# Weight matrices of five experts converted to bfloat16 in DRAM during mixing, in an encoder block with 16 experts

**Profiler page.** One profiled execution on the slowest core, in us unless ns is written; L12 is line 12 of the kernel. 1 busy time (PEld: TensorE's weight loads), 2 busy tenths in 40 slices (PEclk: granted clock), 3 DMA queues, 4 the chain that ended last, 5 costly groups with the idle time before them and its releaser, 6 DMA issues.

```text
span 3043.7 us, 28629 instructions; the slowest of 8 cores (3025.1 to 3043.7 us)
## 1 busy us (share of the span) xinstructions
PE 2002.2 (66%) x9160; PEld 897.1 (29%) x9160; DVE 1234.3 (41%) x1524; ACT 805.1 (26%) x1263; POOL 659.0 (22%) x577
## 2 busy tenths in 40 slices
PE   3758777783758877774000988788788783656655
PEld 1323333331323333332000444334343331222221
DVE  2466543332466633334998221111111110444444
ACT  2302133333311223333000221111111111444444
POOL 1000000000000000001100556565565561122222
PEclk9879988886979988887555999899899897777777
DMA  8130022115112012223400899999999996122221
GB/s 165 49 51 5 0 70 61 48 65 124 56 20 44 1 30 68 70 70 126 136 0 14 231 295 270 284 291 264 288 291 266 292 271 128 63 85 87 78 94 50
DMA packets 109394, 373.02 MB, mean 123 GB/s; under 512 B 10944, under 2 KB 15808, under 8 KB 109248
## 3 DMA queue, kind: packets, MB, share of 16 engines
q1 hardware_dynamic: 85344, 300.07, 31.1%
q0 software_dynamic: 23904, 71.12, 13.2%
HBM read 316.43 MB, written 75.50 MB: 129 GB/s over the span
## 4 chain that ended last, share of the span: by engine, by line
PE 32%; DMA 26%; DVE 20%; ACT 9%; issue 7%; POOL 6%; DVEq 0%; ACTq 0%; POOLq 0%; SPq 0%
PE ps L372 13%; DMA stage<-w_exp_gate 11%; DMA stage<-w_exp_down 6%; PE ps L407 5%; DMA stage<-w_exp_up 5%; PE ps L468 4%; DVE ti L943 2%; DVE affT L945 2%; POOL we L273 2%; DVE tv L941 2%; DMA WA<-w_in 2%; PE ps L453 2%; POOL st L345 2%; DVE e L1000 1%; PE ps L539 1%
## 5 line engine op out<-in xcount | busy, mean ns | idle before, releaser
L273 POOL CAST we<-stage 128x2048 bf16<-128x2048 f32 x192 | 374.5, 1952 | 841.0 <-DMA stage<-w_exp_gate 709.8
L372 PE MATMUL ps<-hT,WA 128*128 128x512 bf16 x1792 | 428.7, 399 | 61.4 <-POOLq L205 32.1
L407 PE MATMUL ps<-vpad,dg 128*128 128x512 bf16 x992 | 235.1, 400 | 102.4 <-DVE dg L845 102.4
L372 PEld LDWEIGHTS ps<-hT,WA 128*128 128x128 bf16 x1792 | 181.1, 102 | 295.8 <-issue 106.8
L520 PE MATMUL ps<-xgT,we 128*128 128x512 bf16 x1024 | 244.8, 382 | 4.4 <-POOL we L273 3.4
L539 PE MATMUL ps<-we,hidT 128*128 128x512 bf16 x1024 | 244.4, 397 | 1.7 <-DVE hidT L967 1.5
L525 PE MATMUL ps<-xgT,we 128*128 128x512 bf16 x1024 | 241.9, 379 | 0.0
L967 DVE TENSOR_TENSOR hidT<-ps,sge 128x512 bf16<-128x512 f32 x128 | 88.6, 692 | 360.4 <-PE ps L525 340.9
L568 PE MATMUL ps<-Wpg,h3T 128*128 128x512 bf16 x512 | 176.5, 507 | 39.3 <-DVE pT L990 39.3
L468 PE MATMUL ps<-Wout,mg 128*128 128x512 bf16 x512 | 163.5, 495 | 19.3 <-DVE mg L919 19.3
L696 ACT ACTIVATE sge<-ps 128x512 f32<-128x512 f32 x128 | 76.4, 597 | 365.1 <-PE ps L520 359.3
(11 more groups left out here) (144 smaller groups left out, 2619.5 us busy)
## 6 DMA issues: line engine op xcount, KB each, us to landing
stage<-w_exp_gate SPq DMA_DIRECT2D x64, 1024.0 KB
stage<-w_exp_up SPq DMA_DIRECT2D x64, 1024.0 KB
stage<-w_exp_down SPq DMA_DIRECT2D x64, 1024.0 KB
xtA<-x SPq DMA_DIRECT2D x40, 512.0 KB, 5.4
acc_scr<-x1t SPq DMA_DIRECT2D x32, 512.0 KB, 2.7
x<-acc_scr SPq DMA_DIRECT2D x32, 512.0 KB, 4.2
out<-ot SPq DMA_DIRECT2D x32, 512.0 KB, 3.0
xtC<-x SPq DMA_DIRECT2D x24, 512.0 KB, 5.4
```

The lines of the kernel that those rows point to most:

```text
L273: e.tensor_copy(out=WE[ex % 2][c // 4][:, 2 * (c % 4):2 * (c % 4) + 2, :], in_=stage[ch % NST][:]).then_inc(sem["wc"], 1)
L372: r = e.matmul(psf(bank), lhsT=W[:, k, c0:c0 + 128], rhs=hT[:, k, b * 512:(b + 1) * 512], start=(k == 0), stop=(k == 7))
L407: r = e.matmul(psf(Q % 4), lhsT=dg[Q % 2][:, k, :], rhs=vpad[:, i, b * 512 + k: b * 512 + k + 512], start=(k == 0), stop=(k == 30))
```

**Timings so far.**

| | us |
|---|---|
| median of 3 runs | 3047.28 (3045.01 to 3048.25) |
| the profiled execution, its own time | 3045.33 |
| its span on the slowest core (core 1) | 3043.7 |
| spans of the other cores | 3025.1 to 3042.7 |
| TensorE busy | 2002.2 (66%) |
| VectorE busy | 1234.3 (41%) |
| ScalarE busy | 805.1 (26%) |
| GpSimd busy | 659.0 (22%) |
| moved by DMA | 373.02 MB; HBM read 316.43 MB, written 75.50 MB |

**Task.**

```python
for i in range(DEPTH):                         # DEPTH = 1
    h = rms_norm(x, norm1_g[i])
    z = h @ w_in[i]                            # 1024 -> 3584
    gates = sigmoid(z[..., c3:] + b_gate[i])
    y_conv = conformer_conv(...)               # GLU, depthwise conv of 31, layer norm, swish, 512 -> 1024
    y_pool = multiscale_pool(...)              # means over 2/4/8/16 tokens, then 128 -> 256 by group
    merged = gates[..., :D] * y_conv + gates[..., D:] * y_pool
    x = x + merged @ w_out[i]
    x = x + expert_choice_ffn(rms_norm(x, norm2_g[i]), ...)
    g = sigmoid(rms_norm(x, norm3_g[i]) @ w_ple_gate[i] + b_ple_gate[i])
    x = x + g * rms_norm(p[i] @ w_ple[i], ple_norm_g[i])
return rms_norm(x, final_g)

def expert_choice_ffn(h, w_router, w_gate, w_up, w_down):      # 16 experts, 256 tokens each per sequence
    aff = softmax(h @ w_router)
    top_val, top_idx = top_k(swapaxes(aff, 1, 2), 256)
    xg = h[top_idx]
    hid = silu(xg @ w_gate) * (xg @ w_up)      # each expert: three 1024 x 1024 matrices, float32 in DRAM
    ye = (hid @ w_down) * top_val
    return zeros.at[top_idx].add(ye)
```

**Modification.** Fifteen matrices (gate, up and down of experts 2, 5, 8, 11 and 14) are copied from float32 to bfloat16, DRAM to DRAM, by GpSimd's DMA queue, two transfers each, issued in the stages of mixing. In the expert stage SyncE loads these experts' matrices straight into WE, each when the expert two before has finished with that buffer, and GpSimd has no casts for them. The other eleven experts keep the staging buffers and the casts.

```diff
--- before.py
+++ after.py
@@ -29,10 +29,13 @@
 NF = 5
 NST = 4
 
+CONV = (2, 5, 8, 11, 14)
+DIRECT = tuple(ex for ex in range(16) if ex not in CONV)
+
 
 DMA_SEMS = (["su", "sw"] + ["xld%d" % i for i in range(NXT)]
             + ["wa", "wrest", "xc0", "xc1", "xc2", "xc3", "x1s0", "x1s1", "h2s0", "h2s1"]
-            + ["wl%d" % i for i in range(NST)] + ["xg0", "xg1", "sc0", "sc1", "sc2", "sc3", "wf"]
+            + ["wl%d" % i for i in range(NST)] + ["wcv", "wb0", "wb1", "wb2"] + ["xg0", "xg1", "sc0", "sc1", "sc2", "sc3", "wf"]
             + ["%s%d" % (n, i) for n in ("fx", "fp", "fo") for i in range(NF)])
 
 OP_SEMS = ["bar", "setup",
@@ -83,6 +86,14 @@
     H2 = dram("h2_scr", [TOK, D], BF16, "Internal")
     ACC = dram("acc_scr", [TOK, D], F32, "Internal")
     W32 = (w_eg, w_eu, w_ed)
+    W16 = [dram("w16_%d" % m, [len(CONV), D, D], BF16, "Internal") for m in range(3)]
+
+    def ndirect(ex):
+
+        return sum(1 for d in DIRECT if d < ex)
+
+    def nconv(ex):
+        return sum(1 for d in CONV if d < ex)
 
     arena = nc.alloc_sbuf_tensor("arena", [128, 206 * K // 4], F32)
     base = nc.lookup_mloc(arena).addr
@@ -239,11 +250,20 @@
                 e.wait_ge(sem["h2s%d" % k], 16 * 8 * (s + 1))
             barrier(e, 3 * s + 3)
 
-        for ch in range(12 * NE):
-            ex, m, c = ch // 12, ch % 12 // 4, ch % 4
-            if ch >= NST:
-                e.wait_ge(sem["wc"], ch - NST + 1)
-            e.dma_start(out=stage[ch % NST][:], in_=W32[m][ex, c * 256:(c + 1) * 256, :].rearrange("(k p) f -> p k f", p=128)).then_inc(sem["wl%d" % (ch % NST)], 16)
+        for ex in range(NE):
+            if ex in CONV:
+                if ex == CONV[0]:
+                    e.wait_ge(sem["wcv"], 32 * 3 * len(CONV))
+                for m in range(3):
+                    e.wait_ge(sem["eu" if m < 2 else "dn"], 8 * (ex - 1))
+                    e.dma_start(out=WE[ex % 2][m][:], in_=W16[m][nconv(ex), :, :].rearrange("(k p) f -> p k f", p=128)).then_inc(sem["wb%d" % m], 16)
+                continue
+            for c12 in range(12):
+                m, c = c12 // 4, c12 % 4
+                ch = 12 * ndirect(ex) + c12
+                if ch >= NST:
+                    e.wait_ge(sem["wc"], ch - NST + 1)
+                e.dma_start(out=stage[ch % NST][:], in_=W32[m][ex, c * 256:(c + 1) * 256, :].rearrange("(k p) f -> p k f", p=128)).then_inc(sem["wl%d" % (ch % NST)], 16)
         barrier(e, 7)
         e.dma_start(out=pgb[:], in_=gains[3, :].partition_broadcast(128)).then_inc(sem["su"], 16)
         e.dma_start(out=fgb[:], in_=gains[4, :].partition_broadcast(128)).then_inc(sem["su"], 16)
@@ -266,7 +286,9 @@
     def pool_program(e):
         def cast(ex, c):
 
-            ch = 12 * ex + c
+            if ex in CONV:
+                return
+            ch = 12 * ndirect(ex) + c
             if ex >= 2:
                 e.wait_ge(sem["eu" if c < 8 else "dn"], 8 * (ex - 1))
             e.wait_ge(sem["wl%d" % (ch % NST)], 16 * (ch // NST + 1))
@@ -277,6 +299,13 @@
         e.dma_start(out=bple_row[:], in_=b_ple).then_inc(sem["sw"], 16)
         for k in range(8):
             e.dma_start(out=WA[:, k, 0:1536], in_=w_in[k * 128:(k + 1) * 128, 0:1536]).then_inc(sem["wa"], 16)
+        def convert(pos):
+
+            i, m = pos // 3, pos % 3
+            for h in range(2):
+                e.dma_start(out=W16[m][i, h * 512:(h + 1) * 512, :], in_=W32[m][CONV[i], h * 512:(h + 1) * 512, :],
+                            max_dma_last_dim=2048).then_inc(sem["wcv"], 16)
+
         for k in range(4):
             e.dma_start(out=Wco[:, k, :], in_=w_co[k * 128:(k + 1) * 128, :]).then_inc(sem["wrest"], 16)
         for g in range(4):
@@ -287,10 +316,16 @@
             if s == 1:
                 for k in range(8):
                     e.dma_start(out=WA[:, k, 0:1536], in_=w_in[k * 128:(k + 1) * 128, 0:1536]).then_inc(sem["wa"], 16)
+            for pos in range(8 * s, 8 * s + 3):
+                convert(pos)
             barrier(e, 3 * s + 1)
             for k in range(8):
                 e.dma_start(out=WA[:, k, :], in_=w_in[k * 128:(k + 1) * 128, 1536:3584]).then_inc(sem["wa"], 16)
+            for pos in range(8 * s + 3, 8 * s + 5):
+                convert(pos)
             barrier(e, 3 * s + 2)
+            for pos in range(8 * s + 5, 8 * s + 8 if s == 0 else 15):
+                convert(pos)
             barrier(e, 3 * s + 3)
 
         def gather(ex):
@@ -510,7 +545,11 @@
             Wg, Wu, Wd = WE[sl]
             e.wait_ge(sem["xTa"], 2 * ex + 2)
             e.wait_ge(sem["xTd"], 2 * ex + 2)
-            e.wait_ge(sem["wc"], 12 * ex + 8)
+            if ex in CONV:
+                e.wait_ge(sem["wb0"], 16 * (nconv(ex) + 1))
+                e.wait_ge(sem["wb1"], 16 * (nconv(ex) + 1))
+            else:
+                e.wait_ge(sem["wc"], 12 * ndirect(ex) + 8)
             for f in range(8):
                 F = 8 * ex + f
                 if F >= 2:
@@ -528,7 +567,10 @@
                 transposes_x(ex + 1, 0)
                 transposes_x(ex + 1, 1)
             e.wait_ge(sem["hid"], 8 * ex + 8)
-            e.wait_ge(sem["wc"], 12 * ex + 12)
+            if ex in CONV:
+                e.wait_ge(sem["wb2"], 16 * (nconv(ex) + 1))
+            else:
+                e.wait_ge(sem["wc"], 12 * ndirect(ex) + 12)
             for q in range(4):
                 for h in range(2):
                     g = 4 * ex + q
```

**Outcome.** Run time went down by 1.5%.

The changed kernel takes 3001.96 us (median of 4 runs, 2999.92 to 3143.55), against 3047.77 us for the kernel before in the same session. The ratio is 0.985, with a 95% interval of 0.9828 to 0.9873: 46 us faster, where 92 were forecast, and above the range of 2925 to 2995 us.

The account below looks back on a forecast made before the run. The prediction took the expert stage, where the change acts first, to be bound by DMA transfers. From 3047 us it took off 94 and 10, then added 5 and 7, giving 2955 us, range 2925 to 2995.

Parts of the forecast that it names:

- The failed step: Mixing stages: most conversion DMA time hides because TensorE and VectorE pace them; token tiles and weight loads come 7 us later.
- The DMA work of the conversions: Mixing: 63 MB read and 31 MB written, about 283 us of DMA time at 333 GB/s if both count.
- The prediction's own way to a slower time: Mixing: loads queue behind conversion bursts, half of 283 us shows before barriers, adding 141 us to 3094 us; slower 0.05.
- Five experts save 94 us of DMA time: Expert stage: weights take 18.9 us as bfloat16 instead of 37.8 as float32, saving 18.9 us for each of five experts.
- rows of 2 KB: Expert weight loads: 2 KB rows in place of 4 KB may load less efficiently; 5 us allowed.
- Transfers still bind: Expert stage: three experts need about 145 us of DMA against 132 us of TensorE, so nearly all the saving reaches the end.
- TensorE's floor is near 44 us a turn: Expert stage: of 54.6 us per expert, TensorE idles 8.9 and loses about 1.8, so its own floor is near 44.
- a denser stage keeps its clock: Expert stage: TensorE kept busy holds the full granted clock of 1.00 (2.4 GHz), so density shouldn't cost clock.
- 94 + 10 - 5 = 99 us from the experts: Expert stage: 94 us of DMA saved, 10 from slack after expert 2's early cast-free load, less 5 for 2 KB rows.

**Why the prediction was wrong.**

The forecast was 2955 us, in a range of 2925 to 2995 us; the change took 3001.96 us. The main cause of the measured outcome is that the expert stage became 88 us shorter, and the main cause of the miss is that mixing (all stages ahead of the search for top tokens) became 35 us longer, where 7 were forecast. Each was run alone. With the bfloat16 loads and only three matrices converted the kernel took 2957.5 to 2963.0 us, 85 to 90 us less than the 3047.7 us of the kernel before; with the conversions and no bfloat16 loads it took 3080.5 and 3091.5 us, 33 to 44 us more. The miss of 47 us is 28 us in mixing (35 less 7), 11 us in the expert stage (88 where 99 were forecast) and 9 us because the slowest core gained less than the mean, less 2 us that the final stage gained.

- *The failed step: "Its stages use the DMA engines to 0.15 to 0.20 over 1400 us, and TensorE and VectorE pace them, so most of this hides: 7 us."* The DMA work of the conversions was sized well, 283 us forecast and 297 measured. Wrong was the belief that a low share of the engines makes room for it anywhere. (The two values are of two stretches of the kernel before; over the whole of mixing its share was 0.22 in the mean, and from 0.00 to 0.98 in stretches of 50 to 100 us.) The conversions are issued in blocks at the head of each stage, and a block fills the engines completely: share 1.02 from 50 to 100 us, where TensorE's first-projection stage draws 0.5 MB token tiles through three buffers. On the slowest core a tile took 17.4 us instead of 3.8, ScalarE waited 31.1 us for tiles instead of 8.3, and the two first-projection stages grew by 19 and 12 us. With all fifteen matrices still converted, and the six of the first-projection stages moved into the convolution stages, the first-projection stages were back at 154.1 and 154.8 us, the convolution stages stayed at 185.8 us under a DMA share of 1.03, and the kernel took 2960.6 to 2980.2 us. The prediction's own way to a slower time, that tile and weight loads queue behind bursts of conversions, was right in kind; at 141 us it was too large by four times.
- *Five experts save 94 us of DMA time, less 5 us for rows of 2 KB.* The difference of 89 us was right in size, its parts less so. The float32 loads of five experts are 15360 pieces of 4 KB at 207 ns (19.8 GB/s on one engine), 199 us over 16 engines where the forecast had 189. The bfloat16 loads are 15360 pieces of 2 KB at 118 ns (17.3 GB/s), 114 us. That saves 85 us. At the rate of the 4 KB pieces they would take 99 us, so the allowance of 5 us should have been 14. The whole queue of these loads gave back 97 us on core 5 and 105 us on core 1.
- *Transfers still bind; TensorE's floor is near 44 us a turn; a denser stage keeps its clock.* All three held. Three turns took 151 us where the forecast had 145, against 168 us before where it had 164. Turns without a wait take 43.7 us, the granted clock was 1.00 (2.4 GHz) between 2100 and 2150 us, and from expert 3 to 14 the DMA engines are busy nearly all the time.
- *94 + 10 - 5 = 99 us from the experts.* 88 in the change and 90 with only three matrices converted, so the shortfall doesn't come from mixing. About as much as is missing lies in an order that the sum left out: in the turns of the experts that are cast, GpSimd issues the gather of the next tokens behind its last cast, it lands some 13 us later beside the weight loads, and TensorE waits (53.8 us in all on core 1). With the gather issued one turn earlier the stage took 749.6 us, against 759.6 us with the late gather on the same chip, one trace of each. The gain was in two turns near the ends of the stage; between them the transfers set the time either way. What the shortfall consists of on the first chip was not measured apart.
- *The metric.* The loss in mixing was 16 us on one core and 46 us on another. The mean of six cores gained 54 us, the slowest core 45.

**What to carry to other kernels.**

Ask of work moved into idle time not only whether the resource is idle on average, but what else needs it in the stretch where the block will stand, and how many buffers that has in hand: conversions of 100 us of DMA time cost nothing under a stage that reads almost nothing, and those of 61 us cost 19 us under one that takes a tile about every 8 us with three buffers. Price a removed transfer by its DMA time and then look for small transfers in the same queues that the next step waits for, here the gather; they can take back part of the saving. Try the two halves of such a change apart, since one figure for the whole hides both.

**What the hardware showed that I had not expected.**

- A converted piece took about the time of a plain piece that reads as much, not of one that writes as much. A piece that reads 2 KB and writes 1 KB took 98 ns in the median, against 84 ns for a plain load of 2 KB, and casting loads that write 4 KB (and read 8) took 324 ns against 159 ns for a plain 4 KB. So engines full of conversions show 142 GB/s written, against 333 GB/s on float32 weight loads. On average, beside the tile loads, a piece took 159 ns.
- Fewer and larger pieces are not simply better. Loads in pieces of 16 KB (806 ns each) used 15 us less DMA time than in pieces of 2 KB, and the stage got 35 us longer: gathers on the other queue landed in up to 33.3 us instead of 18.2, and TensorE waited 96.3 us for them on core 1 instead of 57.5.
- The chip matters beside the kernel: the same kernel before took 3045 to 3053 us on one chip and 3030.8 to 3034.6 us on another, more than the late gather costs. The expert stage of the change took 769.1 us on the first, and unaltered in another kernel 759.6 us on the second.
